# Second matrices of experts 2 to 31 issued from ScalarE's DMA queue

### Which function is being tuned?

```
def moe_ffn(xn, w_router, b_router, w1, b1, w2, b2):
    logits = xt @ w_router + b_router
    top_v, top_i = lax.top_k(logits, 4);  gates = softmax(top_v)
    # for each expert e, for its tokens xb:
    hcat = xb @ w1[e] + b1[e]                  # w1[e]: 1024 x 2048, fp32, 8 MB
    glu = minimum(hcat[:, 0::2], 7.0)
    lin = clip(hcat[:, 1::2], -7.0, 7.0)
    act = glu * sigmoid(1.702 * glu) * (lin + 1.0)
    y = act @ w2[e] + b2[e]                    # w2[e]: 1024 x 1024, fp32, 4 MB
    out[tokens of e] += y * gate
```

### What was edited?

The four transfers of w2(e+2) leave SyncE's program, and ScalarE issues them after its last activation of expert e, without a wait of their own on `down_used`. SyncE issues only w1, so there is one order for all experts. ScalarE's loop over 32 experts becomes a loop over 15 pairs with these loads and one over the last pair without them.

```diff
-            def load_pair(pair, order):
-                for odd, matrix in order:
-                    e = pair * 2 + (2 + odd)
-                    if matrix == "w1":
-                        for u in range(8):
-                            sp.wait_ge(up_used, pair * 16 + (8 * (1 + odd) + u + 1))
-                            load_up(e, u)
-                    else:
-                        for v in range(4):
-                            sp.wait_ge(down_used, pair * 8 + (4 * odd + v + 1))
-                            load_down(e, odd, v)
-            with sp.Fori(0, NE // 4) as pair:
-                load_pair(pair, ((0, "w2"), (0, "w1"), (1, "w2"), (1, "w1")))
-            with sp.Fori(NE // 4, NE // 2 - 1) as pair:
-                load_pair(pair, ((0, "w1"), (0, "w2"), (1, "w1"), (1, "w2")))
+            with sp.Fori(0, NE // 2 - 1) as pair:
+                for odd in range(2):
+                    for u in range(8):
+                        sp.wait_ge(up_used, pair * 16 + (8 * (1 + odd) + u + 1))
+                        load_up(pair * 2 + (2 + odd), u)
...
-            with act.Fori(0, NE) as e:
+            def act_expert(pair, odd, loads):
+                e = pair * 2 + odd
...
                 act.wait_ge(pickg_turned, e + 2)
                 act.wait_ge(scattered, e + 1)
                 nc.scalar.activation(sgT, ps[:, 7, 0:T], ACT.Copy).then_inc(sgT_ready, 1)
+                if loads:
+                    for v in range(4):
+                        act.dma_start((odd_slot[v] if odd else expert_ring[:, 8 + v, :]).rearrange("p (a n) -> p a n", a=2),
+                                      w2[0, e + 2, v * 2 * P:(v + 1) * 2 * P, :].rearrange("(a p) n -> p a n", p=P)
+                                      ).then_inc(odd_loaded[v] if odd else expert_loaded[8 + v], 16)
+            with act.Fori(0, NE // 2 - 1) as pair:
+                for odd in range(2):
+                    act_expert(pair, odd, True)
+            with act.Fori(NE // 2 - 1, NE // 2) as pair:
+                for odd in range(2):
+                    act_expert(pair, odd, False)
```

### Where does the old version spend its time?

How to read it: one execution, slowest core, us unless ns; L and a number is a source line. 1 busy time by engine, 2 the same in 40 slices (tenths; PEclk the granted TensorE clock), 3 DMA queues, 4 the chain that set the end, 5 groups by cost and what they waited for, 6 DMA issues and landing times.

```text
span 1256.5 us, 18575 instructions
## 1 busy us (share of the span) xinstructions
PE 1140.2 (91%) x7118; PEld 545.4 (43%) x7119; DVE 368.4 (29%) x721; ACT 261.7 (21%) x387; POOL 204.8 (16%) x170
## 2 busy tenths in 40 slices
PE   6989899897999999999989898999999999998886
PEld 6968888884333333333323333333333333333332
DVE  6895844325311211111111111112111112111113
ACT  7655444445200100111000000001000011000002
POOL 7795558753000000000000000000000000000000
PEclk8999999897999999999999999999999999999999
DMA  7553334966999999999999999999999999999995
GB/s 231 154 153 122 101 118 135 378 233 210 397 412 418 418 418 418 418 419 418 418 418 417 418 418 418 419 418 418 418 417 418 419 418 417 418 418 418 418 419 212
DMA packets 93141, 444.15 MB, mean 353 GB/s; under 512 B 8716, under 2 KB 8760, under 8 KB 60216
## 3 DMA queue, kind: packets, MB, share of 16 engines
q1 hardware_dynamic: 92584, 441.65, 88.3%
q0 software_dynamic: 528, 2.10, 0.7%
HBM read 442.67 MB, written 1.05 MB: 353 GB/s over the span
## 4 chain that ended last, share of the span: by engine, by line
PE 39%; DMA 29%; SPq 21%; DVE 6%; issue 3%; ACT 1%; DVEq 0%; ACTq 0%
DMA expert_ring<-in_w_dram 29%; PE ps L1222 13%; SPq L363 11%; PE ps L1525 10%; SPq L367 9%; PE ps L1547 6%; PE ps L1556 2%; PE ps L1510 2%; PE ps L1309 1%; DVE front_ring L1084 1%; DVE expert_ring L890 1%; PE ps L1426 1%; DVE expert_ring L868 1%; PE ps L1401 1%; PE ps L1214 1%
## 5 line engine op out<-in xcount | busy, mean ns | idle before, releaser
L1525 PE MATMUL ps<-expert_ring,front_ring 128*64 128x512 f32 x2048 | 476.3, 604 | 65.9 <-DMA expert_ring<-in_w_dram 61.2
L1525 PEld LDWEIGHTS ps<-expert_ring,front_ring 128*64 128x64 f32 x2048 | 134.6, 137 | 384.9 <-issue 205.8
L471 POOL TENSOR_TENSOR w_lo<-front_ring,w_hi 128x512 fp32r<-128x512 f32 x136 | 186.7, 1401 | 87.8 <-ACT w_hi L534 87.7
L1167 DVE TENSOR_SCALAR front_ring<-ps 128x512 f32<-128x512 f32 x32 | 22.1, 692 | 459.4 <-PE ps L1469 459.4
L755 ACT ACTIVATE front_ring<-front_ring 128x512 f32<-128x512 f32 x32 | 20.1, 629 | 490.1 <-DVE front_ring L1167 490.1
L1547 PE MATMUL ps<-expert_ring,front_ring 128*64 128x512 f32 x512 | 113.4, 595 | 0.7
L534 ACT ACTIVATE w_hi<-front_ring 128x1024 fp32r<-128x1024 f32 x68 | 71.3, 1053 | 47.6 <-PE ps L1222 46.4
L1181 DVE CAST front_ring<-bias_rows 128x64 bf16 x32 | 6.3, 195 | 245.9 <-PE ps L1547 245.9
L1547 PEld LDWEIGHTS ps<-expert_ring,front_ring 128*64 128x64 f32 x512 | 36.5, 137 | 68.2 <-issue 68.2
L1556 PE MATMUL ps<-front_ring 64*128 64x512 f32 x264 | 65.6, 615 | 0.6 <-DVE front_ring L1184 0.6
L1222 PE MATMUL ps<-A_hi,w_hi 128*128 128x256 f32 x192 | 57.3, 298 | 9.3 <-DVE A_lo L790 5.0
(11 more groups left out here) (248 smaller groups left out, 1224.3 us busy)
## 6 DMA issues: line engine op xcount, KB each, us to landing
expert_ring<-in_w_dram SPq DMA_DIRECT2D x319, 1024.0 KB, 21.2
KxT<-in_w_dram SPq DMA_DIRECT2D x16, 1024.0 KB, 23.5
qxT<-in_w_dram SPq DMA_DIRECT2D x16, 1024.0 KB, 24.4
Vx<-in_w_dram SPq DMA_DIRECT2D x16, 1024.0 KB, 25.3
hnT<-in_w_dram SPq DMA_DIRECT2D x16, 1024.0 KB, 23.4
front_ring<-in_w_in_dram SPq DMA_DIRECT2D x28, 512.0 KB, 3.7
front_ring<-in_wkv_x_dram SPq DMA_DIRECT2D x16, 512.0 KB, 3.9
front_ring<-in_w_out_dram SPq DMA_DIRECT2D x8, 512.0 KB, 3.8
```

The source lines that it names most:

```text
L471: nc.gpsimd.tensor_tensor(w_lo[:, w % RING, cols], raw[:, w % RING, cols], w_hi[:, w % RING, cols].bitcast(F32), ALU.subtract).then_inc(lo ...
L1167: nc.vector.tensor_scalar_min(as_banks(glu), h_pair[:, :, :, 0], LIMIT).then_inc(glu_ready, 1)
L1525: last = nc.tensor.matmul(ps[64 * j:64 * j + 64, 4 + c, :], src[:, k, :], expert_ring[:, k, j * 1024 + c * GW:j * 1024 + (c + 1) * GW], st ...
```

### What were the times without the change?

| what | value |
|---|---|
| time, median of 3 runs | 1256.86 us (1256.81 to 1256.95) |
| the profiled execution's own time | 1258.51 us |
| its span | 1256.5 us |
| TensorE busy, matmul | 1140.2 us (91%) |
| VectorE busy | 368.4 us (29%) |
| ScalarE busy | 261.7 us (21%) |
| moved by DMA | 444.15 MB, mean 353 GB/s |
| SyncE's queue, share of 16 DMA engines | 88.3% |
| chain that ended last | PE 39%, DMA 29%, SyncE's queue 21%, DVE 6% |

### What happened to the run time?

Change in run time: +1.2%.

The changed kernel takes 1270.99 us (median of 4 runs, 1269.83 to 1272.42) against 1256.9 us before (1256.81 to 1257.86): ratio 1.0116, 95% interval 1.0103 to 1.0130, so 14.1 us slower. The profiled execution after took 1269.83 us with a span of 1267.8 us, 11.3 us more than the span before. The profile before came from an execution 1.6 us above its median, the one after from the fastest of its four, so the traces show 11.3 of the 14.1 us.

What follows compares the result with a forecast made beforehand. The expert loop was taken as bound by bytes at 418 GB/s, not by TensorE. Only the end was to cost time, w1(31) landing last: 1256.9 + 1238.7 - 1231.5 = 1264.1 us; predicted 1264 us, range 1258 to 1272.

Steps and rivals of the forecast that it cites:

- its middle costs nothing: Middle of the expert loop: two queues keep something in flight, the rate holds at 418 GB/s, no time is lost.
- The rival: Experts 4 to 17 on ScalarE's queue: a cost for each such expert, about 2.4 us (0.2%) stays; no chance given.
- direction: Whole kernel: the change makes it slower, chance 0.80; within 0.2% 0.13, faster 0.07.
- the last w1 starts a fixed tail of 25.0 us: End: everything behind the last w1 matmuls' start, up matmuls to norm, takes 1256.5 - 1231.5 = 25.0 us as before.
- that TensorE waits for the last w1: End: w1(31) lands last, at about 1238.7 instead of 1231.5 us, and everything behind it depends on that landing.
- 7.2 us for the order: End: w1(31) landing last instead of w2(31) moves the last w1 from 1231.5 to 1238.7 us.
- The step: End: the DMA engines finish at about 1238.7 us, from 3.7 us at a full share of 1.02; w1(31) lands then.
- With 16 MB of buffers something should always be in flight: Expert loop: the buffers keep transfers running, so the rate should hold and the middle cost nothing.
- early: End: w2(31), issued after expert 29, lands early, so w1(31) is the last to land, at about 1238.7 us.
- The sum: Whole kernel: 1256.9 + 1238.7 - 1231.5 = 1264.1 us.
- the range: Whole kernel: 1258 to 1272 us around a predicted 1264 us.

### Why was the prediction right about the cause and wrong about the size?

**The main cause, as measured.** The change gave up the order in which the kernel before fetched its last matrices: for experts 18 to 31 first matrix, then second. In the changed kernel the second matrix of expert 31 landed at 1234.2 us and its first at 1242.4 us, with 25.0 us of work behind the first matrix's last unit. The kernel before with this order undone and nothing else, still all in SyncE's queue, took 1266.26 us against 1256.25 us: 0.79% longer, where the change cost 1.16%. About 10 of the 14 us are the order alone. Most of the rest is a hole in the transfers at the start of the loop, worth 3 to 4 us (below).

**Right: the loop is bound by bytes, and its middle costs nothing.** It was forecast that the rate would hold at 418 GB/s and that late first matrices would not slow the loop. The trace shows 418 GB/s in the middle with both queues. With ScalarE's queue used only for experts 4 to 17 the time was that of before, ratio 1.0001 (0.9992 to 1.0010). And the changed kernel with only the second matrices of experts 2 and 3 put back in SyncE's queue took 1266.14 us, where the one-queue kernel with the same order at the end took 1266.26 us. The rival, that each expert whose second matrix goes through ScalarE's queue costs something for good, falls.

**Right: direction, and that the last w1 starts a fixed tail of 25.0 us.** The tail is 25.0 us in the traces of the kernel before, the changed one, and those that changed only the order.

**Wrong in the changed kernel: that TensorE waits for the last w1.** The forecast had the end set by the landing of w1(31), which everything behind it waits for. It did land last, at 1242.4 us, but TensorE reached it only at 1242.84 us. Its last wait for a transfer was for the last unit of expert 30, at 1216.40 us, and 26.4 us of its own work followed. Sharing the rate had made that unit late: it was used 24.6 us before 1241.0 us, where the mean busy share puts the end of the transfers (1240 + 0.20 x 5 / 1.02). In the one-queue kernel with the order undone it was used 28.0 us before that point (1210.43 against 1238.4 us), and there TensorE did wait for the last w1, at 1240.48 us. These 3.4 us of lateness did not show because an expert is only 26.4 us of work against 30.1 us of transfers, and one expert still lay ahead. That the two limits met within half a microsecond was luck, and the forecast had not priced the second one.

**Wrong in size: 7.2 us for the order.** The step took 1238.7 us, worked out from the mean busy share of the DMA engines, for the landing of the last unit. The engines do not stop together. In the kernel before, the last transfer was issued at 1218.33 us and landed 23.2 us later, at 1241.5 us. In the one-queue kernel with w1 last, the same reckoning gives 1238.4 us, but the share was still 0.24 and 0.20 in the two halves of a microsecond after 1238.5, and TensorE was released at 1240.48 us. From release to release the term is 1240.48 - 1231.49 = 9.0 us; 1.8 us were missing.

**Wrong: "With 16 MB of buffers something should always be in flight".** The prediction put the start of the loop at nothing; it looked only at the end and the steady middle, and not at refills that are issued later than their buffer is free. At the start only w1(1) was left in flight when the second matrix of expert 0 was being used. Before, the slots of that second matrix were refilled one by one as they came free, from 330.85 us; now all four wait for ScalarE's last copy of the expert, until 335.34 us, and the DMA engines run at a share of 0.67 and 0.68 for 10 us. The windows price that hole at 3.3 us. With the second matrices of experts 2 and 3 put back in SyncE's queue it was gone: worth 4.0 us where those of experts 30 and 31 were put back too (1264.81 to 1260.83 us), and 0.22% with the end as changed, with overlapping intervals. In the steady middle the same delay cost no transfers: the rate stayed at 418 GB/s.

**Wrong in a detail that did not matter:** w2(31) does not land "early". ScalarE's queue got about as many packets as SyncE's (379 and 373 in 10 us), with about half the bytes in each, and the last of its four transfers took 31.7 us. It landed 8 us before the last w1, and that was enough.

The sum is then 9.0 + 3.3 = 12.3 us where 7.2 was forecast, against 12.9 to 16.3 us by the interval of the ratio. In the pair of traces the difference is 11.3 us, but the gather for the first expert came 0.9 us earlier in the trace after (301.91 instead of 302.81 us), so there the loop and its tail took 12.2 us more. The remaining 1 to 2 us of the median are no larger than what single runs of one kernel differ by (1269.83 to 1272.42 us), and nothing in the traces was tied to them. The measured 1271 us lies near the upper end of the range; the size of the change was missed by a factor of two.

**What the experiments added.** With the second matrices of experts 30 and 31 put back in SyncE's queue behind their first ones, only 6 of the 9 to 10 us came back. With those of experts 2 and 3 put back too, 4.4 us stayed (0.35%, 0.18% to 0.52%). A one-queue kernel that turns its order only for the last two experts lost 0.26% (0.15% to 0.37%) too, and neither had TensorE wait for a transfer in the last two experts. As long as second matrices come ahead of first ones, or share the rate with them, TensorE is late against the bytes, and it catches up by only 30.1 - 26.4 = 3.7 us an expert. By that figure 9 to 10 us need about three experts; that is an estimate, as only turning at expert 18 (nothing lost) and at expert 30 was run. Whether the second queue itself adds the last 0.1% between the two kernels is open, as their intervals overlap.

### What carries over to other kernels?

In this loop, bound by bytes, a second queue bought nothing, and the order of arrival decided both ends. At the end ask which transfer lands last and how much work hangs on it; at the start, what is in flight when the first buffer comes free. When transfers move into a compute engine's program, they are issued when it gets there, not when the buffer is free; and a landing is to be compared with a landing, not with an end worked out from the mean busy share of the DMA engines. Ask also when the compute engine would reach that transfer if it had already landed: the later of the two counts. A loader that deliberately changes its order late in a loop may be buying the end: here the early turn was worth 10 us, and a turn two experts from the end about two thirds of that.

### What did the runs show of the hardware?

- Two queues that both had work got nearly equal numbers of packets, not equal bytes: 373 packets and 2.68 MB against 379 packets and 1.49 MB in 10 us, at a total as high as with one queue (418 GB/s). The queue with the longer rows (8 KB against 4 KB) got the larger part.
- The DMA engines did not finish together: in the one-queue kernel with w1 last their mean busy share was 0.24, 0.20 and 0.04 in the three half microseconds from 1238.5 us on, and TensorE was released at 1240.48 us, 2.1 us behind the end that a full share would give (1238.4 us).
- SyncE's issues of w2 transfers took up to 4.46 us each near the end of the kernel before (that at 1218.33 us took 4.11 us) and 0.38 us at 361.69 us; on ScalarE's queue those from 1200.85 us on took 0.38 us each. What makes an issue long was not tested. Taking SyncE's issuing out of the chain (21% to 0%) gained nothing.
